# Attention on one core: V stationary with two heads in 64 columns each, the result channel-major and scaled by a spread weight, the branches added on GpSimd

## The chip, the cores and the metric

One core of one Trainium2 chip. The metric is the device time of one execution in microseconds.

## What is computed

The reference is a chain of two networks over one sequence of 512 tokens with 1024 channels, all in float32. The first block is a pooling mixer beside a bidirectional mLSTM. The second has two layers, each with an attention and a convolved feed-forward part. Layer 0 is an attention with three branches that are gated and added; layer 1 is a sliding-window attention with a learned sink. Cut to the attention:

```python
# layer 0 (nsa): 16 heads of 64, 4 key heads, gates from a sigmoid
o = gates[..., 0, None] * o_cmp + gates[..., 1, None] * o_slc + gates[..., 2, None] * o_win
return from_q_groups(o) @ w_o
# layer 1 (swa): 16 heads, 2 key heads, window 128, a sink in the denominator
m = jnp.maximum(jnp.max(s, axis=-1, keepdims=True), sink)
p = jnp.exp(s - m)
p = p / (jnp.sum(p, axis=-1, keepdims=True) + jnp.exp(sink - m))
```

With 512 tokens the selected branch takes every block and the window of the third branch covers the whole sequence, so both are causal softmax attentions, with keys and values of their own.

## The kernel before

The sequence stands in 4 tiles of 128 tokens (NT), the channels in 8 tiles of 128 (KT). A linear layer is done in three float32r products (high x high, low x high, high x low) by `channel_major`, tile after tile of weights: SyncE loads a tile into `raw`, ScalarE rounds it to `WH` (`high`), GpSimd subtracts to `WL` (the loop at L321), TensorE multiplies. The activations stand in `XH` and `XL`, channel-major. Each engine has its own instruction stream, in an order written out by hand; semaphores tie them.

Attention runs over units (c, pairs, m, i): i is the tile of 128 queries, c the first channel tile, pairs the number of channel tiles (two heads each), m the branch of layer 0 (0 selected, 1 window; SWA has m = 0 alone). `NSA_UNITS` has 48, `SWA_UNITS` 16. `key_tiles` gives the key tiles of a unit: i + 1 in NSA; 1 for i = 0 and 2 after in SWA. For each unit:

- TensorE, `score` (L1540, masks L1543 and L1544): two heads side by side in 64 rows of the array each, into banks 2 and 3 or 4 and 5;
- VectorE, `maxima` (L1126; in SWA L1129, L1131, L1133 with the sink): negated maximum of each row, signals `nmax`;
- ScalarE, `exps` (L583; in SWA L580 too): exponentials into `PE_`, signals `p_exp`;
- TensorE, `turn` (L1555): transposes into banks 6 and 7;
- `evac`: VectorE (L1141) and ScalarE (L594) copy one bank each to `PT_`;
- TensorE, `output` (L1572): the turned probabilities are the stationary operand, V with a column of ones and padding (96 columns) moves; the result is token-major, its 65th column is the sum of the row;
- VectorE, `output` (L1151 to L1156 in SWA, L1160 to L1166 in NSA): reciprocal of the sum, product with the gate, and product with the result, in NSA added to `OA`, which holds the compressed branch already.

The orders are: TensorE score(v + 2), turn(v + 1), output(v); VectorE maxima(v + 2), evac(v + 1), output(v); ScalarE exps(v + 1), evac(v). After the last unit `attention_out` turns `OA` to channel-major (L1593), ScalarE rounds it to `XH` (L608), VectorE subtracts to `XL` (L723), and `linear` multiplies by the output weights. GpSimd has nothing in the attention.

## Time and profile before

| what | value |
|---|---|
| median of 3 runs | 1830.36 us (1829.05 to 1831.05) |
| the profiled execution | 1830.13 us, its span 1828.3 us |
| TensorE matmul busy | 1692.8 us, 93% of the span |
| VectorE | 1047.2 us, 57% |
| ScalarE | 585.4 us, 32% |
| GpSimd | 575.0 us, 31% |
| chain that ended last | TensorE 78%, VectorE 15%, ScalarE 3% |
| mean granted TensorE clock | 0.974 of full speed |

NSA's attention lies at 654 to 828 us of the span, SWA's at 1315 to 1393. Rows are read so: start in us, length in us, engine, line, operation, what it writes and reads, shape, how many in a row were merged; in brackets how long the engine idled before it and what ended that. Engines: PE TensorE matmul, PEld its weight load, DVE VectorE, ACT ScalarE, POOL GpSimd. A float32 matmul shows as two passes, each with a weight load.

### The profile page before, as it was taken

How to read it: one execution, taken by the hardware profiler on the slowest of the kernel's cores; microseconds unless marked ns; L12 is line 12 of the kernel's file. 1: busy time of each engine (PE TensorE's matmuls, PEld its weight loads, DVE VectorE, ACT ScalarE, POOL GpSimd, SP SyncE). 2: the span in 40 equal slices, each digit the busy share in tenths (PEclk: the TensorE clock that was granted, in tenths of full speed). 3: DMA queues.
4: the chain of work that ended last, by engine and by line, in shares of the span. 5: the costliest groups of instructions: out<-in, count | busy, mean ns of one | idle time of the engine just before them, and what ended most of it. 6: DMA issues, size and time to landing. Idle time of an engine off the chain costs nothing.

```text
span 1828.3 us, 20608 instructions
## 1 busy us (share of the span) xinstructions
PE 1692.8 (93%) x8180; PEld 1339.7 (73%) x8180; DVE 1047.2 (57%) x1503; ACT 585.4 (32%) x926; POOL 575.0 (31%) x244
## 2 busy tenths in 40 slices
PE   5899998979988889999999999998899999999996
PEld 4678646557767767778788887886678788887885
DVE  6991224475896467762655555447864555556444
ACT  4212333344311344443322222224343322222223
POOL 2344301125432200003344443443301444444443
PEclk9999999999988999999999999999899999999998
DMA  6222201104221100001223222222201222232231
GB/s 228 72 92 92 81 1 35 35 23 179 81 75 52 47 13 1 1 1 69 81 92 104 93 96 88 93 95 90 82 1 35 81 100 97 92 104 92 81 103 47
DMA packets 37567, 133.75 MB, mean 73 GB/s; under 512 B 4560, under 2 KB 4960, under 8 KB 36960
## 3 DMA queue, kind: packets, MB, share of 16 engines
q1 hardware_dynamic: 34992, 123.22, 19.3%
q10 hardware_dynamic: 2480, 9.22, 1.4%
q8 instruction: 65, 1.06, 0.2%
q14 instruction: 30, 0.25, 0.0%
HBM read 130.33 MB, written 2.10 MB: 72 GB/s over the span
## 4 chain that ended last, share of the span: by engine, by line
PE 78%; DVE 15%; ACT 3%; issue 2%; POOL 1%; ACTq 0%; DMA 0%; DVEq 0%; POOLq 0%
PE ps L1313 15%; PE ps L1315 15%; PE ps L1314 15%; PE ps L1572 5%; PE ps L1612 4%; PE ps L1614 4%; PE ps L1613 4%; PE ps L1540 3%; PE ps L1555 3%; PE ps L1340 2%; DVE sb_arena L776 2%; DVE sb_arena L796 1%; DVE sb_arena L1004 1%; PE ps L1544 1%; PE ps L1414 1%
## 5 line engine op out<-in xcount | busy, mean ns | idle before, releaser
L323 POOL TENSOR_TENSOR sb_w_lo<-sb_raw,sb_w_hi 128x1024 fp32r<-128x1024 f32 x227 | 556.8, 2453 | 1215.8 <-ACT sb_w_hi L357 1215.8
L1313 PE MATMUL ps<-sb_x_hi,sb_w_hi 128*128 128x512 f32 x1464 | 583.9, 399 | 63.4 <-DVE sb_arena L983 17.2
L1314 PE MATMUL ps<-sb_x_lo,sb_w_hi 128*128 128x512 f32 x1464 | 576.3, 394 | 0.0
L1315 PE MATMUL ps<-sb_x_hi,sb_w_lo 128*128 128x512 f32 x1464 | 576.0, 393 | 0.0
L357 ACT CAST sb_w_hi<-sb_raw 128x1024 fp32r<-128x1024 f32 x227 | 238.7, 1052 | 724.1 <-PE ps L1315 540.7
L1313 PEld LDWEIGHTS ps<-sb_x_hi,sb_w_hi 128*128 128x128 f32 x1464 | 278.9, 190 | 136.8 <-issue 20.5
L1315 PEld LDWEIGHTS ps<-sb_x_hi,sb_w_lo 128*128 128x128 f32 x1464 | 278.9, 191 | 59.6
L1314 PEld LDWEIGHTS ps<-sb_x_lo,sb_w_hi 128*128 128x128 f32 x1464 | 279.3, 191 | 57.9 <-issue 1.5
L1200 DVE TENSOR_TENSOR sb_x_lo<-sb_arena,sb_x_hi 128x512 fp32r<-128x512 f32 x44 | 97.6, 2229 | 117.3 <-ACT sb_x_hi L633 117.3
L1612 PE MATMUL ps<-sb_x_hi,sb_w_hi 128*128 128x512 f32 x352 | 139.1, 395 | 8.7 <-DVE sb_x_lo L1200 8.7
L1613 PE MATMUL ps<-sb_x_lo,sb_w_hi 128*128 128x512 f32 x352 | 138.7, 394 | 0.0
L1614 PE MATMUL ps<-sb_x_hi,sb_w_lo 128*128 128x512 f32 x352 | 138.4, 393 | 0.0
L1208 DVE TENSOR_TENSOR sb_arena<-ps,sb_rstd 128x512 f32<-128x512 f32 x44 | 30.4, 692 | 165.7 <-PE ps L1315 165.3
L1212 DVE SCALAR_TENSOR_TENSOR sb_arena<-sb_arena,sb_cols 128x512 f32<-128x512 f32 x44 | 119.9, 2725 | 1.6
L583 ACT ACTIVATE sb_arena<-ps,sb_small 128x256 f32<-128x256 f32 (+3 forms) x192 | 81.8, 498 | 87.0 <-DVE sb_small L1126 86.9
L1572 PE MATMUL ps<-sb_arena 128*128 128x96 f32 x864 | 105.3, 274 | 0.0
L1572 PEld LDWEIGHTS ps<-sb_arena 128*128 128x128 f32 x864 | 101.8, 193 | 0.0
L1612 PEld LDWEIGHTS ps<-sb_x_hi,sb_w_hi 128*128 128x128 f32 x352 | 67.1, 191 | 23.3 <-issue 9.5
L628 ACT ACTIVATE sb_arena<-sb_arena 128x512 f32<-128x512 f32 x44 | 27.8, 633 | 171.8 <-DVE sb_arena L1214 171.8
L1540 PE MATMUL ps<-sb_arena 64*128 64x256 f32 (+3 forms) x384 | 74.5, 466 | 3.9 <-issue 3.9
L1614 PEld LDWEIGHTS ps<-sb_x_hi,sb_w_lo 128*128 128x128 f32 x352 | 67.2, 191 | 14.3
L1613 PEld LDWEIGHTS ps<-sb_x_lo,sb_w_hi 128*128 128x128 f32 x352 | 67.2, 191 | 14.1
(234 smaller groups left out, 1608.3 us busy)
## 6 DMA issues: line engine op xcount, KB each, us to landing
sb_raw<-in_w SPq DMA_DIRECT2D x227, 512.0 KB, 3.2
sb_resid<-in_x SPq DMA_DIRECT2D x8, 256.0 KB, 6.0
sb_arena<-in_cmp_w1k ACTq DMA_DIRECT2D x1, 2048.0 KB, 9.5
sb_arena<-in_cmp_w1v ACTq DMA_DIRECT2D x1, 2048.0 KB, 15.3
out<-sb_resid SPq DMA_DIRECT2D x8, 256.0 KB, 2.1
sb_arena<-in_pool_w ACTq DMA_DIRECT2D x1, 1024.0 KB, 5.2
sb_arena<-in_invc ACTq DMA_DIRECT2D x1, 1024.0 KB, 7.2
sb_arena<-in_wg ACTq DMA_DIRECT2D x1, 768.0 KB, 8.4
```

The costliest lines, as they stand in the source:

```text
L323: nc.gpsimd.tensor_tensor(WL[:, w % SPL], raw[:, w % RAW], WH[:, w % SPL].bitcast(F32), ALU.subtract).then_inc(tile_split, 1)
L357: nc.scalar.copy(WH[:, w % SPL], raw[:, w % RAW]).then_inc(hi_made, 1)
L1200: nc.vector.tensor_tensor(XL[:, f % 4], MID[:, f], XH[:, f % 4].bitcast(F32), ALU.subtract).then_inc(xl_ready, 1)
L1212: step.mark(nc.vector.scalar_tensor_tensor(CV[:, b], AP_[:, b, 1:1 + S], w[1], CV[:, b], ALU.mult, ALU.add))
L1313: mm(out, WH[:, s, k], XH[:, k], start=(k == 0), stop=False)
L1314: mm(out, WH[:, s, k], XL[:, k], start=False, stop=False)
L1315: ins = mm(out, WL[:, s, k], XH[:, k], start=False, stop=(k == KT - 1))
L1540: mm(s_[hh], QN[half, c + r, P * i:P * (i + 1)], K[half, k0:k0 + n], start=True, stop=False)
L1572: ins = mm(PS[:, v % 2, to:to + VN], PT_[:, v % 2, hh, p0:p0 + P], v_rows[0 if swa else m][:, at:at + VN], start=(n == 0), stop=(n == len( ...
L1612: mm(psum(k), WH[:, s, k], XH[:, x], start=(f == 0), stop=False)
L1613: mm(psum(k), WH[:, s, k], XL[:, x], start=False, stop=False)
L1614: ins = mm(psum(k), WL[:, s, k], XH[:, x], start=False, stop=(f == FT - 1))
```

## The change

- `output` on TensorE: V is stationary (128 x 64, no column of ones), the turned probabilities move. Each head has 64 columns of the array, so its result lands in 64 partitions and is channel-major. All pairs of a unit move in one matmul: 2 x key tiles matmuls of 128 x pairs columns.
- The sum of a row now comes from `accum_out` of each exponential. VectorE's new `weight` makes 1 / (sum + sink part), or 1 / sum times the gate, token-major.
- That weight is needed along the free axis, in 64 partitions each: TensorE spreads it, with the weight broadcast to 64 columns as the stationary operand and the identity moving (2 x pairs matmuls of 128 columns). ScalarE's new `copy_weight` brings it from PSUM to `WB`; VectorE's `output` is one product of the two, into `TO`.
- GpSimd's `attention_out` adds the compressed branch (`CO`) and both others in NSA, and makes `XH` and `XL` of each channel tile and query tile. It stands ahead of the weight split of tile 2 of each `_o` stage.
- The turning after the attention goes; TensorE waits for `o_done` of the last unit and, in the first output tile, for `merged` at each k.
- The compressed branch's `c_out` has the operands swapped too (8 matmuls of 128 columns in place of 4 of 256).

The diff, cut to its core (the old bodies of `output` and `attention_out` on VectorE and ScalarE are in the code above):

```diff
+MERGED = {"nsa_o": 3 * KT, "swa_o": NT * KT + 3 * KT}
...
-        VS, VW = carve(o + 10240, NT, NG, 65), carve(o + 11280, NT, NG, 65)
-
-        VN = 96
-        v_rows = [arena[:, o + 10240 + 1040 * m:o + 10240 + 1040 * (m + 1) + VN - 65] for m in range(2)]
-        v_pad = arena[:, o + 12320:o + 12352]
+        VS, VW = carve(o + 10240, NT, NG, DH), carve(o + 11264, NT, NG, DH)
         o1 = o + 12352
         CW1 = [carve(o1 + 4096 * i, 16, 2 * P) for i in range(2)]
-        OA = carve(o1, NT, 8, 2, DH)
+        CO = carve(o1, KT, S)
+        TO = [[carve(o1 + 4096 + 512 * u + 256 * m, 2, P) for m in range(2)] for u in range(2)]
...
+        WB = carve(o1 + 5120, 2, 2, P)
...
+            step = Steps(pool, o_step)
+
+            def attention_out(stage, units, v0, swa):
+
+                pool.wait_ge(tile_used, W0[stage])
+                if not swa:
+                    pool.wait_ge(cs_out, 2 * NT)
+                n, groups = (1 if swa else 2), len(units) // (1 if swa else 2)
+                for u in range(groups):
+                    c, pairs, m, i = units[n * u]
+                    t = TO[u % 2][0][:, 0:pairs]
+                    at = slice(P * i, P * (i + 1))
+                    pool.wait_ge(o_done, v0 + n * u + 1)
+                    if not swa:
+                        step.mark(nc.gpsimd.tensor_tensor(t, t, CO[:, c:c + pairs, at], ALU.add))
+                        pool.wait_ge(o_done, v0 + 2 * u + 2)
+                        step.wait()
+                        step.mark(nc.gpsimd.tensor_tensor(t, t, TO[u % 2][1][:, 0:pairs], ALU.add))
+                        step.wait()
+                    for r in range(pairs):
+                        step.mark(nc.gpsimd.tensor_copy(XH[:, c + r, at], t[:, r]))
+                        step.wait()
+                        nc.gpsimd.tensor_tensor(XL[:, c + r, at], t[:, r], XH[:, c + r, at].bitcast(F32), ALU.subtract
+                                                ).then_inc(merged, 1)
+
             for w in range(NW):
+                if w == W0["nsa_o"] + 2:
+                    attention_out("nsa_o", NSA_UNITS, 0, False)
+                if w == W0["swa_o"] + 2:
+                    attention_out("swa_o", SWA_UNITS, len(NSA_UNITS), True)
...
-                    nc.scalar.copy(OA[:, i, 4 * gp:4 * gp + 4].rearrange("p c a d -> p (c a d)"), psum(4 + gp)
+                    nc.scalar.copy(CO[:, 4 * gp:4 * gp + 4, P * i:P * (i + 1)], psum(4 + gp).rearrange("p (c t) -> p c t", t=P)
...
-                                                       bias=nmr[:, v % 4, hh, r:r + 1])
+                                                       bias=nmr[:, v % 4, hh, r:r + 1],
+                                                       accum_out=sums[:, v % 4, hh, r:r + 1])
...
+                def copy_weight(v):
+                    c, pairs, m, i = units[v - v0]
+                    act.wait_ge(o_mm, v + 1)
+                    if v >= 2:
+                        act.wait_ge(o_done, v - 1)
+                    nc.scalar.copy(WB[:, v % 2, 0:pairs], PS[:, v % 2, 2 * P:2 * P + P * pairs].rearrange("p (r q) -> p r q", q=P)
+                                   ).then_inc(w_copied, 1)
+
                 last = v0 + len(units)
                 exps(v0)
                 for v in range(v0, last):
                     if v + 1 < last:
                         exps(v + 1)
                     evac(v)
-
...
+                    if v > v0:
+                        copy_weight(v - 1)
+                copy_weight(last - 1)
...
+                def weight(v):
+                    c, pairs, m, i = units[v - v0]
+                    dve.wait_ge(p_exp, v + 1)
+                    total, out = sums[:, v % 4, :, 0:pairs], wn[:, v % 4, :, 0:pairs]
+                    inv = tot[:, :, 0:pairs]
+                    if v >= 4:
+                        dve.wait_ge(o_mm, v - 3)
+                    if swa:
+                        step.mark(nc.vector.tensor_tensor(inv, total, esk[:, v % 4, :, 0:pairs], ALU.add))
+                        step.wait()
+                        nc.vector.reciprocal(out, inv).then_inc(w_ready, 1)
+                    else:
+                        g = GT[:, i].rearrange("p (g r x) -> p g r x", g=NG, x=3)
+                        g = g[:, 2 * (c // 4):2 * (c // 4) + 2, c % 4:c % 4 + pairs, 1 + m]
+                        step.mark(nc.vector.reciprocal(inv, total))
+                        step.wait()
+                        nc.vector.tensor_tensor(out, inv, g, ALU.mult).then_inc(w_ready, 1)
+                    dve.wait_ge(w_ready, v + 1)
+
                 def output(v):
                     c, pairs, m, i = units[v - v0]
                     dve.wait_ge(o_mm, v + 1)
...
-
+                    u = (v - v0) // (1 if swa else 2)
+                    if u >= 2:
+                        dve.wait_ge(merged, chunks[u - 2])
+                    dve.wait_ge(w_copied, v + 1)
+                    nc.vector.tensor_tensor(TO[u % 2][m][:, 0:pairs], PS[:, v % 2, 0:P * pairs].rearrange("p (r q) -> p r q", q=P),
+                                            WB[:, v % 2, 0:pairs], ALU.mult).then_inc(o_done, 1)
+
+                chunks, done = [], NT * KT if swa else 0
+                for c, pairs, m, i in units:
+                    if m == (0 if swa else 1):
+                        done += pairs
+                        chunks.append(done)
                 last = v0 + len(units)
                 maxima(v0)
                 maxima(v0 + 1)
                 evac(v0)
                 for v in range(v0, last):
+                    weight(v)
                     if v + 2 < last:
                         maxima(v + 2)
                     if v + 1 < last:
                         evac(v + 1)
                     output(v)
-
-            def attention_out(stage, n0):
-                for c in range(KT):
-                    dve.wait_ge(oa_mm, n0 + c + 1)
-                    lo(stage, c, psum(2 + c % 6))
...
+                    if j == 0 and stage in MERGED:
+                        pe.wait_ge(merged, MERGED[stage] + k + 1)
+                    elif j == 0:
+                        pe.wait_ge(xh_ready, X0[stage] + k + 1)
+                        pe.wait_ge(xl_ready, X0[stage] + k + 1)
...
+                for c in range(KT):
+                    gp, r = c // 4, c % 4
+                    if i >= 1 and r == 0:
+                        pe.wait_ge(cs_out, 2 * (i - 1) + gp + 1)
+                    ins = mm(PS[:, 4 + gp, P * r:P * (r + 1)], BDV[:, gp, 2 * (c % 2):2 * (c % 2) + 2].rearrange("p r d -> p (r d)"),
+                             PTC[i % 2][:, c // 2], start=True, stop=True)
+                    if r == 3:
...
+                    pe.wait_ge(w_ready, v + 1)
+                    for r in range(pairs):
+                        for hh in range(2):
+                            mm(PS[DH * hh:DH * hh + DH, v % 2, P * (2 + r):P * (3 + r)],
+                                     wn[:, v % 4, hh, r:r + 1].broadcast_to([P, DH]), ident[:], start=True, stop=True)
                     js = key_tiles(i, swa)
...
+                    V = (VS, VW)[m]
+                    for n, j in enumerate(js):
+                        for hh in range(2):
+                            g = hh if swa else 2 * (c // 4) + hh
+                            pt = PT_[:, v % 2, hh, 0:P * pairs * len(js)].rearrange("p (r j q) -> p j r q", r=pairs, q=P)
+                            ins = mm(PS[DH * hh:DH * hh + DH, v % 2, 0:P * pairs].rearrange("p (r q) -> p r q", q=P), V[:, j, g],
+                                     pt[:, n], start=(n == 0), stop=(n == len(js) - 1))
                     ins.then_inc(o_mm, 1)
 
                 last = v0 + len(units)
...
                     if v + 1 < last:
                         turn(v + 1)
                     output(v)
-
-            def attention_out(stage, n0, units):
-                pe.wait_ge(o_done, units)
-                for c in range(KT):
-                    if c >= 6:
-                        pe.wait_ge(xl_ready, X0[stage] + c - 5)
-                    for i in range(NT):
-                        ins = nc.tensor.transpose(PS[:, 2 + c % 6, P * i:P * (i + 1)], OA[:, i, c].rearrange("p a d -> p (a d)"),
-                                                  ident[:])
-                    ins.then_inc(oa_mm, 1)
...
-            attention_out("nsa_o", 0, len(NSA_UNITS))
+            pe.wait_ge(o_done, len(NSA_UNITS))
```

## Rows read from the trace of the kernel before

**Rows 1.** Windows: busy us (count) of each engine, clock, DMA share.
```profile
core 0: us, PE busy (x) PEld busy (x) DVE busy (x) ACT busy (x) POOL busy (x), PEclk, DMA share, GB/s
760.00:818.50 58.50, 58.50 (x447) 45.61 (x446) 39.45 (x90) 26.73 (x48) 0.00 (x0) 1.00 0.00 1
...
1310.00:1320.00 10.00, 4.95 (x28) 3.00 (x28) 6.41 (x11) 3.28 (x4) 2.35 (x1) 0.62 0.21 70
```

**Rows 2.** Timeline of a unit with i = 1 in NSA, some engines left out.
```profile
700.19 1.23 DVE L1126 TENSOR_REDUCE sb_small<-ps 128x4 f32<-128x1024 f32 x1 [0.49 <-PE ps L1544]
...
700.80 1.92 PE L1572 MATMUL ps<-sb_arena 128*128 128x96 f32 x16
...
702.66 0.70 PE L1540 MATMUL ps<-sb_arena 64*128 64x256 f32 x4
702.76 0.18 DVE L1160 RECIPROCAL sb_small<-ps 128x4 f32<-128x4 f32 x1 [0.75 <-PE ps L1572]
702.89 0.60 ACT L594 COPY sb_arena<-ps 128x512 f32<-128x512 f32 x1
...
703.18 0.86 DVE L1166 SCALAR_TENSOR_TENSOR sb_arena<-ps,sb_small,sb_arena 128x64 f32<-128x64 f32 x4
...
703.29 0.28 PE L1544 MATMUL ps<-sb_masks,sb_identb 128*128 128x128 bf16 x2
...
707.00 0.92 PE L1540 MATMUL ps<-sb_arena 64*128 64x384 f32 x4
```

**Rows 3.** Timeline of units with i = 0, 2 and 3 in NSA, VectorE and ScalarE.
```profile
665.08 0.69 DVE L1126 TENSOR_REDUCE sb_small<-ps 128x4 f32<-128x512 f32 x1
...
666.82 0.39 ACT L594 COPY sb_arena<-ps 128x256 f32<-128x256 f32 x1
667.67 0.69 DVE L1126 TENSOR_REDUCE sb_small<-ps 128x4 f32<-128x512 f32 x1
...
742.82 0.96 DVE L1126 TENSOR_REDUCE sb_small<-ps 128x2 f32<-128x768 f32 x1 [0.26 <-PE ps L1544]
...
744.75 0.48 ACT L594 COPY sb_arena<-ps 128x384 f32<-128x384 f32 x1
...
745.86 0.96 DVE L1126 TENSOR_REDUCE sb_small<-ps 128x2 f32<-128x768 f32 x1 [0.25 <-PE ps L1544]
...
780.71 1.23 DVE L1126 TENSOR_REDUCE sb_small<-ps 128x2 f32<-128x1024 f32 x1 [0.46 <-PE ps L1544]
...
783.13 0.58 ACT L594 COPY sb_arena<-ps 128x512 f32<-128x512 f32 x1
...
784.63 1.23 DVE L1126 TENSOR_REDUCE sb_small<-ps 128x2 f32<-128x1024 f32 x1 [0.47 <-PE ps L1544]
```

**Rows 4.** Timeline of a unit with two key tiles in SWA, VectorE and ScalarE.
```profile
1361.92 1.23 DVE L1129 TENSOR_REDUCE sb_small<-ps 128x4 f32<-128x1024 f32 x1 [1.16 <-PE ps L1544]
...
1363.66 0.21 ACT L580 ACTIVATE sb_small<-sb_small 128x4 f32<-128x4 f32 x1 [2.43 <-DVE sb_small L1133]
1363.77 1.55 ACT L583 ACTIVATE sb_arena<-ps,sb_small 128x256 f32<-128x256 f32 x4
...
1365.19 0.60 ACT L594 COPY sb_arena<-ps 128x512 f32<-128x512 f32 x1
...
1366.48 1.22 DVE L1129 TENSOR_REDUCE sb_small<-ps 128x4 f32<-128x1024 f32 x1 [1.16 <-PE ps L1544]
```

**Rows 5.** GpSimd: timeline beside VectorE, and one line's durations in ns.
```profile
1294.71 2.40 POOL L323 TENSOR_TENSOR sb_w_lo<-sb_raw,sb_w_hi 128x1024 fp32r<-128x1024 f32 x1 [3.03 <-ACT sb_w_hi L357]
...
1295.05 2.62 DVE L983 SCALAR_TENSOR_TENSOR sb_arena<-sb_arena 128x512 f32<-128x512 f32 x1
...
L329 POOL TENSOR_TENSOR sb_arena<-sb_arena x8: 1263/1726/1735, 403.8 to 416.6; 128x512 f32<-128x512 f32 x8
```

**Rows 6.** Groups by line: busy us, mean ns, idle before.
```profile
L1155 DVE TENSOR_TENSOR sb_arena<-ps,sb_small 128x256 f32<-128x256 f32 x16 | 6.8, 424 | 0.6
```

**Rows 7.** Timeline of the end of NSA's attention, TensorE.
```profile
824.79 3.71 PE L1593 MATMUL ps<-sb_ident,sb_arena 128*128 128x128 f32 x32 [1.04 <-DVE sb_arena L1166]
...
828.26 0.48 PE L1313 MATMUL ps<-sb_x_hi,sb_w_hi 128*128 128x512 f32 x1
```

More of the change, by code:

```diff
@@ L62 @@
 NW = _w
[L65 to L66 removed]
+XST = [("in", 8), ("wo_pool", 8), ("wo_m", 8), ("nsa", 8), ("gu0", 8), ("down0", FT),
+       ("swa", 8), ("gu1", 8), ("down1", FT)]
 X0, _x = {}, 0
@@ L231, in build @@
         four = lambda at: small[:, at:at + 16].rearrange("p (v h r) -> p v h r", h=2, r=2)
-        nmx, nmr, rec = four(122), four(138), four(4)
+        nmx, nmr, wn, sums = four(122), four(138), four(4), four(20)
+        tot = small[:, 36:40].rearrange("p (h r) -> p h r", r=2)
         esk, ske = four(60), four(76)
@@ L283, in build @@
             sem(x) for x in ("cs_mm", "cs_arg", "cs_exp", "cs_norm", "cs_t", "cs_tout", "cs_o", "cs_out"))
-        s_mm, nmax, p_exp, pt_mm, pt_d, pt_a, o_mm, o_done = (
-            sem(x) for x in ("s_mm", "nmax", "p_exp", "pt_mm", "pt_d", "pt_a", "o_mm", "o_done"))
-        oa_mm = sem("oa_mm")
+        s_mm, nmax, p_exp, pt_mm, pt_d, pt_a, w_ready, w_copied, o_mm, o_done, merged = (
+            sem(x) for x in ("s_mm", "nmax", "p_exp", "pt_mm", "pt_d", "pt_a", "w_ready", "w_copied",
+                             "o_mm", "o_done", "merged"))
+        o_step = sem("o_step")
         qb_raw, qb_ready = sem("qb_raw"), sem("qb_ready")
@@ L601, in attention @@
                     evac(v)
-            def attention_out(stage, n0):
-                act.wait_ge(tile_used, W0[stage])
-                for c in range(KT):
-                    act.wait_ge(oa_mm, n0 + c + 1)
-                    nc.scalar.copy(XH[:, c], psum(2 + c % 6)).then_inc(xh_ready, 1)
+                    if v > v0:
+                        copy_weight(v - 1)
+                copy_weight(last - 1)
             def residual_squares(stage, q):
@@ L1145, in output @@
                     dve.wait_ge(o_mm, v + 1)
-                    o_ = PS[:, v % 2, 0:2 * pairs * VN].rearrange("p (h r x) -> p h r x", h=2, x=VN)
-                    inv, total, w = (rec[:, n, :, 0:pairs] for n in range(3))
-                    dst = OA[:, i, c:c + pairs].rearrange("p r h d -> p h r d")
-                    if swa:
-                        dve.wait_ge(p_exp, v + 1)
-                        step.mark(nc.vector.tensor_tensor(total, o_[:, :, :, DH], esk[:, v % 4, :, 0:pairs], ALU.add))
-                        step.wait()
-                        step.mark(nc.vector.reciprocal(inv, total))
-                        step.wait()
-                        nc.vector.tensor_tensor(dst, o_[:, :, :, 0:DH], inv.unsqueeze(3).broadcast_to([P, 2, pairs, DH]),
-                                                ALU.mult).then_inc(o_done, 1)
-                    else:
-                        g = GT[:, i].rearrange("p (g r x) -> p g r x", g=NG, x=3)
-                        g = g[:, 2 * (c // 4):2 * (c // 4) + 2, c % 4:c % 4 + pairs, 1 + m]
-                        step.mark(nc.vector.reciprocal(inv, o_[:, :, :, DH]))
-                        step.wait()
-                        step.mark(nc.vector.tensor_tensor(w, inv, g, ALU.mult))
-                        step.wait()
-                        for hh in range(2):
-                            for r in range(pairs):
-                                ins = nc.vector.scalar_tensor_tensor(dst[:, hh, r], o_[:, hh, r, 0:DH], w[:, hh, r:r + 1],
-                                                                     dst[:, hh, r], ALU.mult, ALU.add)
-                                if hh * pairs + r < 2 * pairs - 1:
-                                    step.mark(ins)
-                        ins.then_inc(o_done, 1)
@@ L1489, in c_out @@
                 pe.wait_ge(cs_tout, i + 1)
-                for n in range(4):
-                    if i >= 1 and n % 2 == 0:
-                        pe.wait_ge(cs_out, 2 * (i - 1) + n // 2 + 1)
-                    ins = mm(PS[:, 4 + n // 2, 256 * (n % 2):256 * (n % 2) + 256], PTC[i % 2][:, n],
-                             BDV[:, n // 2].rearrange("p r d -> p (r d)"), start=True, stop=True)
-                    if n % 2 == 1:
+                for c in range(KT):
[5 more added lines that the diff above has]
+                    if r == 3:
                         ins.then_inc(cs_o, 1)
@@ L1628, in _ @@
             attention(SWA_UNITS, len(NSA_UNITS), True)
-            attention_out("swa_o", KT, len(NSA_UNITS) + len(SWA_UNITS))
+            pe.wait_ge(o_done, len(NSA_UNITS) + len(SWA_UNITS))
             linear("swa_o")
```

27 lines of the change are left out of this document (1 added, 26 removed).

## The prediction

> **What bounds the kernel now.** The windows view comes first. In the middle of the first attention (760 to 818.5) TensorE is busy for all of the 58.5 us, VectorE for 39.45, ScalarE for 26.73 and GpSimd for none [rows 1]. So the attention stages run at TensorE's pace, and the other engines have slack there; the question of this change is whether they still have it afterwards.
>
> The unit is what repeats: a tuple (c, pairs, m, i) in `NSA_UNITS` (8 units of two pairs with i = 0, 8 of two pairs with i = 1, 16 of one pair with i = 2, 16 with i = 3) and in `SWA_UNITS` (4 with i = 0, 12 with i = 1 to 3, whose tiles have the shape of i = 1). The timeline gives each period from one row to the same row a unit later: 4.34 us for i = 1, by the score matmuls at 702.66 and 707.00 [rows 2]; 2.59, 3.04 and 3.92 for i = 0, 2, 3 by the reduces [rows 3]; 4.56 in SWA [rows 4].
>
> **TensorE's part of the change.** Output matmuls now: 16 passes from 700.80 to 702.66, 1.86 us for i = 1 (each float32 matmul is two passes), so 0.93, 1.40 and 1.86 for i = 0, 2, 3 with 8, 12 and 16 passes [rows 2]. Afterwards each unit has 2 x pairs matmuls that spread the weight (128 moving columns each) and 2 x key tiles that do the output (128 x pairs columns each), the two heads of a pair in different halves of the array's columns. The nearest row is `score`, whose two heads sit in different halves of the rows: the four passes of a pair take 0.70 us for 256 columns and 0.92 for 384 [rows 2]. So 128 columns more cost 0.22 us for both heads and both passes, which is what one head alone would take: halves of the array run side by side. A pair also has a fixed part: from 702.66 to the mask at 703.29 are 0.63 us, of which 0.44 stream, so 0.19 go to changing from whole array to halves. The change adds one such switch per unit, at most 0.2 us. New cost: i = 0: 0.44 spread + 0.44 + 0.2 = 1.08; i = 1: 0.44 + 0.88 + 0.2 = 1.52; i = 2: 0.22 + 0.66 + 0.2 = 1.08; i = 3: 0.22 + 0.88 + 0.2 = 1.30. TensorE would need 2.74, 4.00, 2.72 and 3.36 us for a unit, and 4.22 in SWA. If that were all, the gain would be -0.15 x 12 + 0.34 x 20 + 0.32 x 16 + 0.56 x 16 = 19.1 us.
>
> **The ring that takes over.** `output(v)` on VectorE now waits for `w_copied`, and `copy_weight(v)` stands in ScalarE's order behind `exps(v + 2)` and `evac(v + 1)`. `exps(v + 2)` waits for `nmax`, made by `maxima(v + 2)`. On VectorE, `weight(v + 1)` and `maxima(v + 3)` are queued behind `output(v)`. So one closed chain runs once per unit: maxima, exps, ScalarE's evac, copy_weight, VectorE's output, weight, next maxima. In the kernel before, VectorE's output waits for TensorE alone, and this ring doesn't exist. Its terms:
> - reduce start to ScalarE's evac start (maxima and exps): 2.70 us for i = 1 [rows 2], 1.74, 1.93 and 2.42 for i = 0, 2, 3 [rows 3], 3.27 in SWA [rows 4];
> - evac until ScalarE can start the next: its row less 0.10, since in SWA the 0.21 us exponent at 1363.66 is followed 0.11 later by the next [rows 4]: 0.29, 0.50, 0.38, 0.48, and 0.50 in SWA [rows 2 to 4];
> - copy_weight: 256 elements from PSUM took 0.39 [rows 3], 512 took 0.60 [rows 2], so 0.39 for two pairs and about 0.29 for one;
> - a hand-over, 0.05: 0.51 us lie between the end of SWA's reduce at 1363.15 and ScalarE at 1363.66, with two small VectorE operations (0.18 each, like the reciprocal [rows 2]) and three hand-overs [rows 4];
> - VectorE's output: one product of PSUM, 0.424 us for 256 elements [rows 6], in proportion 0.29 with a start-up share for 128;
> - weight: reciprocal and product, 0.42 from 702.76 to 703.18 [rows 2].
>
> Sums: i = 0: 1.74 + 0.29 + 0.39 + 0.05 + 0.42 + 0.42 = 3.31; i = 1: 4.48; i = 2: 3.36; i = 3: 3.95; SWA 5.05. Each is longer than TensorE's new need and than the old period, by 0.72, 0.14, 0.32, 0.03 and 0.49. Over 8, 8, 16, 16 and 12 units, with 0.72 for each of SWA's first four: 5.8 + 1.1 + 5.1 + 0.5 + 5.9 + 2.9 = 21.3 us slower, before the two unknown costs.
>
> **accum_out, inside the ring.** No row of before has a ScalarE operation with an accumulated output. There are 4 exponentials a unit with two pairs and 2 with one: 128 in NSA, 64 in SWA, 192. At the low end it is free (it can't make the exponential itself shorter). At the high end it is an instruction of its own that waits for the exponential to finish: 0.21 for a small one plus the lost overlap of 0.10, 0.31 us. As a small instruction that overlaps it costs 0.11 [rows 4]. I take 0.2, midway between these last two: 38.4 us; the ends are 0 and 59.5.
>
> **GpSimd's merge, inside the ring as well.** GpSimd was idle in these stages [rows 1] and now starts an add when `o_done` comes, just when VectorE turns to `weight`. The rows show what this does: GpSimd 1294.71 to 1297.11, and a VectorE operation with two SBUF operands that started at 1295.05 ends at 1297.67, 0.56 after GpSimd let go [rows 5]. The product in NSA's `weight` has two SBUF operands. GpSimd takes 1.263 at best for 512 elements and 2.40 for 1024 [rows 5], so about 0.69 for 256 and 0.41 for 128. The add ends 0.74 (0.46) us after VectorE's output, where the product would start at 0.23: a stall of 0.5 in 16 units and 0.2 in 32, 14.4 us. SWA has the sum with the sink first, before GpSimd starts, but the two small operations of `maxima` fall on the merge's third or fourth operation: 0.25 of at most 0.41, 16 times, 4 us. Together 18.4; the ends are 0 and the whole operations (11.0 + 13.1 + 6.6 = 30.7).
>
> The Trainium skill, SBUF — State Buffer, section Who interferes with whom, says that a VectorE instruction with two SBUF inputs contends with a GpSimd one that reads SBUF, and that the loser blocks for the whole instruction; the trace agrees [rows 5], and without that rule the 18.4 would be 0.
>
> GpSimd's own chain stays hidden: six operations for two units of i = 1, 2 x 0.69 + 4 x 0.41 = 3.0 us, against 8.7 or more. It stands ahead of the split of tile 2 of each `_o` stage, which is first wanted two tiles later.
>
> **The ends of the attention.** PE's 32 transposes go, with ScalarE's and VectorE's copies behind them: 824.79 to 828.26, 3.47 us on the path [rows 7], twice. The copy and product that now end a unit replace the reciprocal chain at about the same length. The last merge, three GpSimd operations of 0.41, ends about 1.5 us later, while the first tile still has seven k steps ahead of it. -7 us. The compressed branch (c_out) streams the same columns, and the dropped memsets are short ones in another stage: 0.
>
> **Sum.** 21.3 + 38.4 + 18.4 - 7 = 71.1 us on the profiled execution's own 1830.13: 1901.2. The median of the runs is 0.2 above that execution, so 1901.
>
> **Rivals.**
> A. The accumulated sum is nearly free and GpSimd doesn't bite: the ring alone, 21.3 - 7 = 14.3, 1844 to 1865 with up to 0.1 for each sum. For it: nothing in the trace prices the sum. Against: ScalarE would have to write a second output in no time. 0.09.
> B. Faster: the ring doesn't bind and TensorE stays the bound. 19.1 + 7 = 26.1 less: 1804. It decides at a ring below 4.34 for i = 1 and 3.04 for i = 2, 0.14 and 0.32 under my bare sums; it would need ScalarE and VectorE to overlap terms that wait for each other. 0.03.
> C. The clock. TensorE at half speed needs 8.0 us for i = 1 units, above the ring. At 1310 to 1320 it was busy for 4.95 of 10 us and the granted clock is 0.62 [rows 1]; after the change it works 60 to 73% of a unit. If all of both stages ran at 1.2 GHz: 0.9 x 12 + 2.2 x 20 + 1.5 x 16 + 2.2 x 16 = 114 more, 2015. Against it: the gaps are 1 to 2 us in each unit and work stands between them. 0.05.
> D. The column halves don't run side by side, so the change doesn't do what it says: output and spread double, to 1.98, 2.87, 1.97 and 2.42. TensorE then needs 3.64, 5.35, 3.61 and 4.48, still at or under the rings with their unknown costs (4.61, 5.78, 3.96, 4.55): 0 to 5 us more, 1901 to 1906, and 1865 in case A. It changes the time little, so it shares the forecast's chance. The Trainium skill, TensorE: Matmul & The Clock Gate, Part 3, says that a weight load overlaps running matmuls only when the row group differs, which column halves don't have; here the whole-array passes overlap their loads with one row group, so no run here shows that cost.
>
> **Chances.** The ring with a price on the sum 0.81, A 0.09, C 0.05, B 0.03, within 0.2% 0.02. The range goes from the ring with nothing on top, 1846, to all costs at their high ends, 21.3 + 59.5 + 30.7 - 7 = 104.5, about 1936. A measurement of this kernel tells about 0.2% (3.7 us) from no change: faster 0.03, same 0.02, slower 0.95.
>
> **What would show it.** After the change TensorE's busy share in the attention falls to 60 to 75%, with gaps ahead of `score` or `turn`; periods near 4.6, 5.8, 4.0, 4.5 and 6.1 us; VectorE's output waiting for ScalarE's copy, and ScalarE's exponentials waiting for maxima in every unit; the small product of `weight` at 0.4 to 0.7 instead of under 0.2 us; a row of its own for the accumulated sum, or longer exponentials. The forecast is wrong if TensorE stays gapless, if copy_weight is early, or if the granted clock drops inside the attention.

## The result and the profile after

The changed kernel takes 1879.76 us (median of 4 runs, 1876.44 to 1880.08) against 1830.63 for the kernel before: 1.0265 times as long, interval 1.0252 to 1.0277. That is 49 us slower, where +71 was forecast. The profiled execution has a span of 1878.3 us against 1828.3, 49.9 more before rounding, and this is the difference that the traces have to explain.

The page: the chain that ended last, then two groups with their idle time and what ended it.

```profile
PE 66%; DVE 19%; ACT 8%; issue 4%; POOL 1%; ACTq 0%; DVEq 0%; DMA 0%; POOLq 0%
...
L615 ACT ACTIVATE sb_arena<-ps,sb_small 128x256 f32<-128x256 f32 (+3 forms) x192 | 93.4, 497 | 104.5 <-DVE sb_small L1158 104.4
...
L1201 DVE TENSOR_TENSOR sb_arena<-ps,sb_arena 128x256 f32<-128x256 f32 (+1 forms) x64 | 22.9, 358 | 121.7 <-ACT sb_arena L634 121.7
```

VectorE's output (L1201) waited 121.7 us, all of it for `copy_weight` (L634), and the exponentials (L615) 104.4 us for the first attention's maxima (L1158). These are the two hand-overs of the forecast ring. The windows show what it does to TensorE, which was busy for all of 58.5 us before [rows 1] (columns as there):

```profile
core 0: us, PE busy (x) PEld busy (x) DVE busy (x) ACT busy (x) POOL busy (x), PEclk, DMA share, GB/s
676.00:720.00 44.00, 34.35 (x290) 21.29 (x288) 23.94 (x43) 22.26 (x90) 12.22 (x26) 1.00 0.00 1
...
780.00:858.00 78.00, 63.83 (x599) 41.82 (x599) 46.83 (x91) 37.42 (x109) 15.36 (x38) 1.00 0.01 1
...
1375.00:1430.00 55.00, 45.76 (x407) 29.73 (x409) 29.25 (x74) 27.77 (x111) 14.79 (x42) 1.00 0.01 1
```

No engine is full: TensorE has 78, 82 and 83%, no other over 60%. That is what a ring looks like. One round for i = 1 in the timeline, some rows left out (it answers to [rows 2]):

```profile
702.64 0.40 ACT L634 COPY sb_arena<-ps 128x256 f32<-128x256 f32 x1
...
703.18 0.42 DVE L1201 TENSOR_TENSOR sb_arena<-ps,sb_arena 128x256 f32<-128x256 f32 x1 [2.25 <-ACT sb_arena L634]
703.52 0.17 DVE L1189 RECIPROCAL sb_small<-sb_small 128x4 f32<-128x4 f32 x1
703.68 0.72 POOL L341 TENSOR_TENSOR sb_arena<-sb_arena 128x256 f32<-128x256 f32 x1 [4.63 <-DVE sb_arena L1201]
703.72 0.70 DVE L1191 TENSOR_TENSOR sb_small<-sb_small,sb_arena 128x4 f32<-128x4 f32 x1
704.46 1.23 DVE L1158 TENSOR_REDUCE sb_small<-ps 128x4 f32<-128x1024 f32 x1
...
704.57 0.66 PE L1599 MATMUL ps<-sb_ident,sb_small 128*64 128x128 f32 x8 [0.59 <-DVE sb_small L1191]
...
705.03 1.06 PE L1607 MATMUL ps<-sb_arena 128*64 128x256 f32 x8
...
705.72 0.47 ACT L615 ACTIVATE sb_arena<-ps,sb_small 128x256 f32<-128x256 f32 x1 [2.67 <-DVE sb_small L1158]
706.02 0.30 PEld L1571 LDWEIGHTS ps<-sb_arena 64*128 64x128 f32 x4 [0.39 <-issue]
...
706.09 0.19 ACT L615 ACTIVATION_READ_ACCUMULATOR sb_arena<-ps,sb_small 128x1 f32 x1
706.18 0.47 ACT L615 ACTIVATE sb_arena<-ps,sb_small 128x256 f32<-128x256 f32 x1
...
707.53 0.59 ACT L627 COPY sb_arena<-ps 128x512 f32<-128x512 f32 x1
708.00 0.40 ACT L634 COPY sb_arena<-ps 128x256 f32<-128x256 f32 x1
```

From reduce to evacuation 704.46 to 707.53, 3.07 us; evacuation to copy 0.47; copy to output 0.54 (702.64 to 703.18); output to reciprocal 0.34; reciprocal to the next reduce 0.94. They sum to 5.36, and copy to copy is 5.36: the ring is closed. Periods, from reduce to reduce, here and in the experiments below (i = 0, 1, 2, 3 and SWA with two key tiles; two numbers where units alternate), and the time of each attention from its first to its last reduce:

| kernel | i=0 | i=1 | i=2 | i=3 | SWA | NSA, us | SWA, us | median |
|---|---|---|---|---|---|---|---|---|
| before | 2.59 | 4.34 | 3.04 | 3.92 | 4.56 | 160.05 | 62.47 | 1830.6 |
| after | 4.15 | 5.35 | 3.77 | 4.35 | 5.38 | 197.98 | 75.59 | 1879.8 |
| e3, GpSimd waits | 3.61 | 4.82 | 3.49 | 4.08 | 5.38 | 182.06 | 75.08 | 1859.1 |
| e4, no sums | 3.79 | 4.99 | 3.59 | 4.18 | 5.02 | 187.03 | 69.92 | 1857.7 |
| e13, evacuation first | 3.88 | 4.87 | 3.39 | 3.87 | 4.90 | 181.00 | 69.80 | 1852.2 |
| e2, weight first | 3.23 | 4.40 | 3.09 | 3.68 | 5.13 | 163.94 | 71.73 | 1831.3 |
| e1, late output | 2.74/2.93 | 3.75 to 4.38 | 2.75/3.03 | 3.40/3.61 | 4.25/4.67 | 153.42 | 63.21 | 1814.6 |
| e12, e1 + e13 | 2.74 | 4.03 | 2.75 | 3.40 | 4.25 | 150.01 | 61.52 | 1809.3 |
| e14, e1 + e2 + e13 | 2.74 | 4.03 | 2.75 | 3.40 | 4.25 | 149.79 | 61.10 | 1806.6 |

Of the 49.9 us, NSA has 37.9 and SWA 13.1; what follows each attention, up to three k steps into the first linear tile, 0.7 and -0.6; the rest, with an earlier start of NSA, -1.2. The ends were forecast at -7. The end of NSA after, TensorE and the engines it waits for (before: [rows 7]):

```profile
857.22 1.84 PE L1607 MATMUL ps<-sb_arena 128*64 128x128 f32 x16
...
859.10 0.27 ACT L634 COPY sb_arena<-ps 128x128 f32<-128x128 f32 x1 [1.58 <-PE ps L1607]
...
860.94 1.95 PE L1607 MATMUL ps<-sb_arena 128*64 128x128 f32 x16
...
863.67 0.80 PE L1343 MATMUL ps<-sb_x_hi,sb_w_hi 128*128 128x512 f32 x1 [0.78 <-DVE sb_arena L1201]
```

```profile
core 0: us, PE busy (x) PEld busy (x) DVE busy (x) ACT busy (x) POOL busy (x), PEclk, DMA share, GB/s
...
853.00:858.00 5.00, 3.02 (x39) 2.60 (x37) 2.83 (x6) 2.67 (x7) 1.20 (x3) 0.94 0.00 0
858.00:864.00 6.00, 3.80 (x31) 3.03 (x29) 1.10 (x4) 0.53 (x2) 0.76 (x2) 0.50 0.01 3
864.00:868.00 4.00, 4.00 (x11) 3.12 (x11) 0.00 (x0) 0.00 (x0) 0.89 (x3) 0.55 0.00 0
```

The transposes are gone, but from 857.4 to 867.6 us the granted clock was 0.50, TensorE's lower level of 1.2 GHz, while the last two units ran one after another: their 16 output passes took 1.84 and 1.95 us, and the linear stage too began at half speed. At full speed such a group takes 1.04 us (e1, shown with e9 below).

### The profile page after: what moved, and what is told of

It is laid out like the page before. It is cut to its first block, busy times and chain, and to the rows that moved or that the text cites. A ratio compares the mean times of both kernels' runs of the same rounds, so it can differ in the third digit from the quotient of the medians.

```text
span 1878.3 us, 21441 instructions
## 1 busy us (share of the span) xinstructions
PE 1689.4 (90%) x8324; PEld 1303.8 (69%) x8324; DVE 1038.3 (55%) x1403; ACT 609.2 (32%) x1166; POOL 645.8 (34%) x420
## 4 chain that ended last, share of the span: by engine, by line
PE 66%; DVE 19%; ACT 8%; issue 4%; POOL 1%; ACTq 0%; DVEq 0%; DMA 0%; POOLq 0%
PE ps L1343 15%; PE ps L1345 15%; PE ps L1344 15%; PE ps L1637 4%; PE ps L1638 4%; PE ps L1639 4%; ACT sb_arena L615 4%; DVE sb_small L1158 2%; DVE sb_arena L811 2%; PE ps L1370 2%; ACT sb_arena L627 1%; DVE sb_arena L831 1%; DVE sb_small L1191 1%; DVE sb_arena L1036 1%; PE ps L1444 1%
## 5 line engine op out<-in xcount | busy, mean ns | idle before, releaser
L1344 PEld LDWEIGHTS ps<-sb_x_lo,sb_w_hi 128*128 128x128 f32 x1464 | 280.6, 192 | 59.1 <-issue 1.7
L615 ACT ACTIVATE sb_arena<-ps,sb_small 128x256 f32<-128x256 f32 (+3 forms) x192 | 93.4, 497 | 104.5 <-DVE sb_small L1158 104.4
L1586 PE MATMUL ps<-sb_ident,sb_arena 128*128 128x128 f32 x432 | 61.1, 282 | 39.6 <-ACT sb_arena L627 36.3
L1201 DVE TENSOR_TENSOR sb_arena<-ps,sb_arena 128x256 f32<-128x256 f32 (+1 forms) x64 | 22.9, 358 | 121.7 <-ACT sb_arena L634 121.7
L1586 PEld LDWEIGHTS ps<-sb_ident,sb_arena 128*128 128x128 f32 x432 | 47.3, 143 | 48.8 <-ACT sb_arena L615 46.3
```

The lines of the kernel that those rows point to most:

```text
L615: ins = nc.scalar.activation(PE_[:, v % 2, hh, n * r:n * (r + 1)], PS[:, 2 + 2 * (v % 2) + hh, n * r:n * (r + 1)], ACT.Exp, bias=nmr[:, v ...
L1344: mm(out, WH[:, s, k], XL[:, k], start=False, stop=False)
L1586: ins = nc.tensor.transpose(PS[:, 6 + hh, P * n:P * (n + 1)], PE_[:, v % 2, hh, P * n:P * (n + 1)], ident[:])
```

## The experiments

Two theories to begin with. The ring: one closed chain through ScalarE's copy and VectorE's output sets the period, and its terms add. The rival: TensorE itself has become slower (halves that don't run side by side, or the wait for the weight ahead of the spread).

**e1: the output on VectorE one unit later.** This opens the ring and leaves all work in place.

```diff
-                    output(v)
+                    if v > v0:
+                        output(v - 1)
+                output(last - 1)
```

> The changed kernel with one thing moved: VectorE's output(v) stands one unit later, behind maxima(v + 3) and evac(v + 2), so maxima no longer queues behind the wait for ScalarE's copy. Ring theory: the closed chain is cut and the unit falls to what TensorE needs, periods near 2.8, 4.0, 2.8 and 3.4 us for i = 0 to 3 (4.15, 5.35, 3.77, 4.35 in the changed kernel) and 4.2 to 4.8 in SWA (5.38); whole time 1805 to 1822 us, below the kernel before. Rival, TensorE is slower itself (its column halves run one after the other, or the change of array mode costs more than 0.2): moving a VectorE instruction does nothing, 1876 to 1884. Rival, GpSimd's contention alone: 1860 to 1866.

1814.64 us, ratio to before 0.9917 [0.9902, 0.9931]: 65 us back, and faster than the kernel before. TensorE's own work had not become slower. Stretches of i = 1 and i = 2 to 3:

```profile
core 0: us, PE busy (x) PEld busy (x) DVE busy (x) ACT busy (x) POOL busy (x), PEclk, DMA share, GB/s
680.00:700.00 20.00, 19.83 (x177) 12.57 (x176) 14.12 (x25) 13.28 (x50) 6.49 (x13) 1.00 0.01 2
760.00:800.00 40.00, 39.88 (x386) 25.99 (x380) 28.57 (x58) 24.16 (x70) 9.78 (x24) 1.00 0.01 2
```

**e2: the weight of the next unit ahead of the output,** so that two small operations leave the ring, and the GpSimd add no longer meets the product.

```diff
+                weight(v0)
                 for v in range(v0, last):
-                    weight(v)
...
                         evac(v + 1)
+                        weight(v + 1)
                     output(v)
```

> The changed kernel with weight(v + 1) ahead of output(v) on VectorE, where VectorE waits for ScalarE's copy anyway. Ring theory: weight's 0.94 us (two pairs), 0.66 (one pair) and 0.41 (SWA), with the stall by GpSimd in them, leave the ring: 16 x 0.94 + 32 x 0.66 + 16 x 0.41 = 42.7 less, about 1837 us (1831 to 1845), periods 3.2, 4.4, 3.1, 3.7 and 5.0. TensorE rival: unchanged, 1876 to 1884.

1831.28 us, ratio 1.0006 [0.9996, 1.0016]. The periods fell by 0.92, 0.95, 0.68 and 0.67 us, which is the row of reciprocal and product (0.94 for i = 1), and by 0.25 in SWA. Taking terms out of the ring shortens it by those terms. In SWA the two operations were 0.41 us of the ring (1413.18 to 1413.59 in the kernel after), so 0.16 came back, and the trace of e2 shows where:

```profile
1369.69 0.46 POOL L346 TENSOR_TENSOR sb_x_lo<-sb_arena,sb_x_hi 128x128 fp32r<-128x128 f32 x1
1369.85 0.31 DVE L1165 TENSOR_TENSOR sb_small<-sb_small 128x4 f32<-128x4 f32 x1
```

VectorE's small subtraction in `maxima` (two operands in SBUF) took 0.31 us in 12 of 16 units, and its row ends at 1370.16, GpSimd's at 1370.15; in the kernel after it took 0.16 in every unit. With the weight no longer between output and maxima, it comes early enough to meet GpSimd's last operation. The whole gain of e2 is 48.5 us where 42.7 were expected: in the profiled executions the attentions gave 37.9 and their ends 8.4.

**e3: GpSimd's adds of NSA also wait for the next weight.** The product then never meets an add.

```diff
                     pool.wait_ge(o_done, v0 + n * u + 1)
                     if not swa:
+                        pool.wait_ge(w_ready, v0 + 2 * u + 2)
...
                         pool.wait_ge(o_done, v0 + 2 * u + 2)
+                        pool.wait_ge(w_ready, min(v0 + 2 * u + 3, v0 + len(units)))
```

> The changed kernel, in NSA GpSimd's two adds also wait for w_ready of the next unit, so they start behind VectorE's small product. Contention theory: the product falls from 0.70 and 0.45 us to 0.16, 16 x 0.54 + 32 x 0.29 = 17.9 us less, about 1862 (1858 to 1867); the periods in NSA fall by 0.54 and 0.29, those of SWA stay. If the 0.70 us are the product's own time and not a stall: 1876 to 1884.

1859.07 us, ratio 1.0160 [1.0145, 1.0176], 20.7 less than after. The product in `weight`, by shape, from the groups by line (busy us, mean ns, idle before), first in the kernel after, then in e3:

```profile
L1191 DVE TENSOR_TENSOR sb_small<-sb_small,sb_arena 128x2 f32<-128x2 f32 x32 | 14.5, 452 | 1.1
...
L1191 DVE TENSOR_TENSOR sb_small<-sb_small,sb_arena 128x4 f32<-128x4 f32 x16 | 10.2, 636 | 0.5
```

```profile
L1194 DVE TENSOR_TENSOR sb_small<-sb_small,sb_arena 128x2 f32<-128x2 f32 x32 | 5.2, 161 | 1.1
...
L1194 DVE TENSOR_TENSOR sb_small<-sb_small,sb_arena 128x4 f32<-128x4 f32 x16 | 2.6, 165 | 0.5
```

NSA became 15.9 us shorter; SWA, where the edit does nothing, kept its period. The rest comes mostly from the two ends of the attentions, where the clock stayed at full speed in this kernel.

**e4: the exponentials without their sums.** `accum_out` is left out, and the sums are set to a constant once.

```diff
-                                                       bias=nmr[:, v % 4, hh, r:r + 1],
-                                                       accum_out=sums[:, v % 4, hh, r:r + 1])
+                                                       bias=nmr[:, v % 4, hh, r:r + 1])
```

> The changed kernel without accum_out; the row sums are a constant set once, so the softmax isn't divided by its sums (that part is left out). If each accumulator read costs the 0.09 us by which ScalarE's exponentials start further apart (0.455 against 0.36), 192 x 0.09 = 17.3 less, about 1862 us (1859 to 1867). If it cost the forecast 0.2: 38 less, 1841. If it is hidden: unchanged.

1857.65 us, ratio 1.0153 [1.0138, 1.0168], 22.1 less than after and just under the expected range. Periods fell by 0.36 for four exponentials and 0.17 to 0.18 for two: 0.09 each. NSA gave 10.95 us, SWA 5.67, together 16.6; the ends gave 5.7 us in the profiled execution, NSA's again at full clock. (That execution was the slowest of its four, and the stages outside the attention took 2.3 us more in it than in the one of after.)

**e13: ScalarE's evacuation ahead of the exponentials,** nothing else.

```diff
+                    evac(v)
                     if v + 1 < last:
                         exps(v + 1)
-                    evac(v)
```

> The kernel after with ScalarE's evacuation ahead of the exponentials and nothing else. By the ring (maxima, exponentials, evacuation, copy of the weight, output, weight, next maxima) this takes one evacuation out of each round, where the turn was long done: 0.28, 0.47, 0.37 and 0.48 us for i=0 to 3: 4.15, 5.35, 3.77, 4.35 become 3.9, 4.9, 3.4, 3.9 us, and 5.38 in the second attention 4.9. 8 x 0.28 + 8 x 0.47 + 16 x 0.37 + 16 x 0.48 + 4 x 0.28 + 12 x 0.47 = 26 us: 1853 us (1849 to 1860). If the evacuation is not on the ring (only the copy's wait for the output's passes on TensorE is): 1876 to 1882.

1852.16 us, ratio 1.0115 [1.0100, 1.0130]. Each period fell by the evacuation's share (0.27, 0.48, 0.38, 0.48, SWA 0.48), as expected to 0.05 us. With e2, e3 and e4 this makes four terms taken out of the ring one at a time. Each shortened the period by its own length, but for the weight of SWA in e2, where a new stall took 0.16 us back.

**e9: the passes of one column half after those of the other, on top of e1,** to see what their being side by side is worth.

```diff
-                    for n, j in enumerate(js):
-                        for hh in range(2):
+                    for hh in range(2):
+                        for n, j in enumerate(js):
```

> e1 (output on VectorE one unit late, 1814.6 us) with the loop over the two column halves outermost in TensorE's output, so that the passes of one half follow each other, in the spread of two-pair units and in all output passes. If passes in different column halves run side by side, this takes it away: in a unit of i=1 four pairs of spread passes at 0.109 and four pairs of output passes at 0.216 us become eight and eight in a row, 0.44 + 0.86 = 1.3 us more; i=0 0.44 + 0.43 = 0.87; i=2 six pairs at 0.109 = 0.65; i=3 eight, 0.87 (their spread keeps its order). 8 x 0.87 + 8 x 1.3 + 16 x 0.65 + 16 x 0.87 = 42 us in the first attention, 4 x 0.87 + 12 x 1.3 = 19 in the second, 61 in all on an engine that is the bound here: 1876 us (1865 to 1880). If the halves only load their weights ahead and the passes are not really side by side: the time of e1, 1812 to 1818.

1824.83 us, ratio 0.9973 [0.9963, 0.9984]: 10 us more than e1. Both expectations missed, the full cost and none. The output of a unit with i = 3 in the timelines, first e1, then e9, and then the windows of e9 for that line alone:

```profile
780.25 1.04 PE L1609 MATMUL ps<-sb_arena 128*64 128x128 f32 x16
```

```profile
781.57 1.53 PE L1609 MATMUL ps<-sb_arena 128*64 128x128 f32 x16
```

```profile
core 0: us, PE busy (x) PEld busy (x), PEclk, DMA share, GB/s
781.50:782.00 0.50, 0.43 (x4) 0.50 (x5) 1.00 0.00 0
782.00:782.36 0.36, 0.36 (x9) 0.36 (x8) 1.00 0.00 0
782.36:782.90 0.54, 0.54 (x10) 0.49 (x6) 1.00 0.00 0
```

The first passes start 0.109 us apart, alone; from 782.00 on two series run side by side, though the program has all of the second half behind the first; the last ones are alone again. These passes took 0.49 us longer where 0.87 was expected; the periods grew by 0.38 us for i = 3, 0.13 for i = 2, and 0.05 at most for i = 1, where the passes still went in pairs. The pairs always begin four passes before the first half is through: at the fifth pass of eight (i = 3), the third of six (i = 2, at 740.70), the first of four (i = 1, at 701.86). So halves do run side by side and this is worth time, and a distance of four passes between them doesn't prevent it. A record doesn't say which half it is, so whether the engine or the program's translation moved them is open. The Trainium skill, TensorE: Matmul & The Clock Gate, Part 3, says that matmuls start strictly in the program's order; this trace does not fit that, unless they were moved before they reached the engine.

**e8, e10 and e5: what is left in e1.** Every second unit of e1 is 0.2 to 0.3 us longer. The product is still held up by the add there, so the first guess was TensorE's wait for the weight. e8 moves the wait and the spread's loop of TensorE's `output` behind the output passes, e10 gives both adds e3's kind of wait (one unit later, since the output is), e5 is e1 with e2's edit. The core of e10:

```diff
+                        pool.wait_ge(w_ready, min(v0 + 2 * u + 3, v0 + len(units)))
...
+                        pool.wait_ge(w_ready, min(v0 + 2 * u + 4, v0 + len(units)))
```

> e1 with the spread of the weight behind the output passes of its unit on TensorE, the wait for w_ready with it. What is left in e1 of waits: every second unit is 0.2 to 0.3 us longer than the other (2.74 and 2.93, 2.75 and 3.03, 3.40 and 3.61 us), where VectorE's small product is held up by a GpSimd add (0.70 us) and TensorE waits for the weight. If that is the cause, the spread behind the output passes hides it: 4 x 0.19 + 8 x 0.28 + 8 x 0.21 + some at i=1 = about 5 us: 1809.5 us (1806 to 1813), units alike. If the long units have another cause (the copies, ScalarE's second copy), 1813 to 1818.

> e1 with both GpSimd adds of the first attention waiting for the next weight on VectorE as well, so that no add runs beside the small product (in the kernel after, this same edit brought 20.8 us on the ring). Off the ring the product's 0.54 us only delays every second spread: the same 5 us as with the spread behind, 1809.5 us (1806 to 1813), the product at 0.16 us in every unit. If the product's stall is not what TensorE waits for: 1813 to 1818.

> e1 with the weight of the next unit already computed ahead of the late output on VectorE (the order of e2 and of e1 together). Alone, e2 brought 48.5 us and e1 65.1. Both act on the same ring, so they don't add: with the ring off the path TensorE is the bound, and what is left is every second unit's wait for the weight, which comes earlier by a copy and an output here: 1811 us (1807 to 1817). If the two take away different waits and add up: under 1800.

1815.86, 1814.52 and 1814.17 us against 1814.64 for e1; none differs from it by more than the runs spread. e5 has all settled units of i = 1 at 4.03 us and NSA at 151.60 in the profiled execution, 1.8 shorter than e1, but its median doesn't show that. The guess fell: in e10 the product takes 162 and 165 ns and the periods are those of e1. What TensorE waits for is in e10's timeline, TensorE and then ScalarE:

```profile
740.73 0.28 PE L1580 MATMUL ps<-sb_masks,sb_identb 128*128 128x128 bf16 x2
741.11 0.84 PE L1591 MATMUL ps<-sb_ident,sb_arena 128*128 128x128 f32 x6
```

```profile
740.40 0.20 ACT L618 ACTIVATION_READ_ACCUMULATOR sb_arena<-ps,sb_small 128x1 f32 x1
740.49 0.48 ACT L630 COPY sb_arena<-ps 128x384 f32<-128x384 f32 x1
```

The turn (L1591) starts 0.14 us after ScalarE's evacuation (L630) ends at 740.97, and that evacuation stood behind both exponentials although the turn it copies (its row ends at 738.92) had been done for 1.57 us. This is a second ring, of two units: maxima, exponentials, evacuation, turn, output, scores.

**e12 and e14: the evacuation first** (the edit of e13), on e1 and on e5.

> e1 with ScalarE's evacuation of a unit ahead of the next unit's exponentials, not behind them. In the trace of the kernel with both GpSimd waits TensorE's turn of every second unit of i=2 stood still from 740.86 to 741.11 us, until ScalarE's evacuation behind the two exponentials had ended (740.49 + 0.48 = 740.97), with the products at 0.16 us. If this chain (maxima, exponentials, evacuation, turn, output, scores: one round in two units) is what is left, every unit now takes the shorter time: 4 x 0.19 + 8 x 0.28 + 8 x 0.21 + some 0.3 at three units of i=1, and in the second attention 6 x 0.35: 8 us, 1807 us (1803 to 1811). If TensorE's own work is what is left: 1813 to 1817. If the exponentials, now behind the turn, start later than the evacuation gives back: over 1818.

> The kernel before this one with the weight of the next unit ahead as well (the order of e5). Its units of i=1 were alike at 4.03 us in e5, against 3.75 to 4.40 in e1, though the whole took the same time. If the chain through ScalarE's evacuation is what is left in e5 too: 1806.5 us (1802 to 1811), level with the run before. If the weight's place still matters once the evacuation is ahead: under 1802 or over 1811.

1809.27 us, ratio 0.9884 [0.9868, 0.9901], and 1806.60, ratio 0.9872 [0.9857, 0.9887]. The alternation is gone in both. e14 in stretches of i = 1, i = 2 to 3 and SWA:

```profile
core 0: us, PE busy (x) PEld busy (x) DVE busy (x) ACT busy (x) POOL busy (x), PEclk, DMA share, GB/s
680.00:700.00 20.00, 20.00 (x180) 12.67 (x178) 12.51 (x26) 13.42 (x50) 7.22 (x16) 1.00 0.01 2
760.00:800.00 40.00, 40.00 (x398) 26.85 (x396) 27.39 (x60) 24.32 (x71) 9.94 (x24) 1.00 0.01 2
1330.00:1350.00 20.00, 20.00 (x192) 13.27 (x189) 13.93 (x35) 13.23 (x51) 6.30 (x18) 1.00 0.01 2
```

TensorE is the bound again. e14 has the lowest median here, 24 us under the kernel before; its runs (1806.21 to 1809.71) and those of e12 (1805.30 to 1809.95) overlap, so what the weight's place adds to e12 is not shown.

**e15: the control.** The kernel before with e13's order alone.

> The kernel before, without the change, with the one edit on ScalarE's order that brought 5 to 8 us to the changed kernel once its output was late: the evacuation ahead of the exponentials. It is the control for what the best version owes to the change. In the kernel before every period of a size is alike (4.34, 3.04, 3.92 us) and TensorE was busy for 20.00 of 20 us and 30.00 of 30 in stretches of i=2 and i=3, so TensorE's own work is the bound and the edit changes nothing: 1830.5 us (1827 to 1834), and the whole gain of the best version (24 us) belongs to the change with its two orders. If the same chain holds the kernel before as well: 1822 to 1827.

1828.81 us, ratio 0.9988 [0.9979, 0.9998]: at most 4 us, most likely 2. The periods are those of before, and in the profiled execution its attentions took 161.58 and 62.69 us, 1.5 and 0.2 longer than before, so these 2 us were not gained there. (One unit with i = 0 took 4.61 us there, where 2.66 had been before; the granted clock was 0.57 from 656 to 660.) So nearly all of e14's gain belongs to the change once its waits are out of the way; a later output alone was not tried on the kernel before. A product that reads output and weight both from PSUM, with no copy on ScalarE, was not tried.

## Why the prediction was right, and where its sizes were off

Forecast 1901 us in 1846 to 1936; measured 1879.8. The direction, the mechanism and the place of it were right. Two signs were off: the periods were forecast at 4.6, 5.8, 4.0, 4.5 and 6.1 us and were 0.15 to 0.7 shorter, and TensorE was busy for 78 to 83% where 60 to 75 had been given. The range itself was added up loosely: the terms give 1844 and 1935, where 1846 and 1936 were written. The sizes, against the two profiled executions:

| term | forecast | measured |
|---|---|---|
| ring without the unknown costs | +21.3 | +18.5 |
| sums of the exponentials | +38.4 | +16.6 |
| GpSimd against VectorE | +18.4 | +15.9 |
| ends of the two attentions | -7 | +0.1 |
| the rest | 0 | -1.2 |
| sum | +71.1 | +49.9 |

The second and third are what e4 and e3 took out of the stages (first to last reduce); the first is the 51.0 of both stages less these 32.5.

**The ring.** Taking the sums (0.36 or 0.18) and the stall (0.54 or 0.28) off the periods of after leaves 3.25, 4.45, 3.31, 3.90 and 5.02 us, against forecasts of 3.31, 4.48, 3.36, 3.95 and 5.05. Five sums of five or six rows each, all within 0.06. Single terms were less exact, and that their errors nearly cancel is luck. From copy to output it was 0.54 where copy and hand-over had been put at 0.44, and from output to reciprocal 0.34 where the whole 0.42 of the output had been taken: VectorE starts its next operation a little before the last one's row ends.

**The accumulated sum: the step that failed.** It was put midway between an overlapping instruction (0.11) and one that doesn't overlap (0.31). It is an instruction of its own:

```profile
L615 ACT ACTIVATION_READ_ACCUMULATOR sb_arena<-ps,sb_small 128x1 f32 x192 | 38.6, 201 | 0.0
```

At 201 ns each these are 38.6 us of busy time, almost the 38.4 of the forecast, but that isn't what they cost: they overlap. The next exponential starts at 706.18, 0.46 after the last at 705.72 and before the read has ended (706.09 + 0.19), and by e4 a read costs 0.36 / 4 = 0.09. The price that would have come near is the one from SWA's small instruction, which begins the next thing 0.11 later [rows 4]. It was the nearest row, and the midpoint between it and a worse case had no row behind it. This term was 22 us too high, as much as the whole forecast was (21); the ends (7 too low), the stall and the ring (2.5 and 2.8 too high) nearly cancel.

**GpSimd.** In NSA the stall was 0.54 and 0.29 per unit where 0.5 and 0.2 were forecast: the add starts 0.16 us after the reciprocal and takes 0.72 (0.45 for 128 elements), and the product's row ends with it, 704.42 against 704.40. In SWA the forecast 4 us were not there: its small operations took 0.15 to 0.18 us, without a stall. It was near: GpSimd's last operation ends at 1414.93 and the subtraction that reads two operands from SBUF starts at 1415.04. In e2 the two meet, and it is stalled by 0.15 us, as the prediction had feared. The rule that the prediction cited from the Trainium skill, SBUF — State Buffer, section Who interferes with whom, held: whoever had gone without it would have missed 16 us.

**The ends.** Without the clock's fall the forecast was near: in e3 the two stretches behind the attentions were 3.3 and 2.1 us shorter than before, 5.4 of the 7. In the profiled execution of after the clock took most of this back: NSA's end is 4.0 us longer than in e3, of which 1.7 are the two groups of output passes (1.84 and 1.95 against 1.04) and 1.8 the first three k steps (3.98 against 2.20). None of the eleven other changed kernels has a fall there, and this stretch is 3.1 to 4.6 us shorter than before in each. Rival C had the clock's fall, but inside the attentions, where it stayed at 1.00 but for SWA's first units, as before [rows 1]; the prediction gave their ends no clock at all.

**The rivals.** A (sum nearly free, no contention, 1844 to 1865) fell on both counts, though the sum was nearer to free than to its forecast. D fell: the passes of the two halves started 0.035 us apart, and the time from the first spread load of i = 1 (704.54) to the next score load (706.02) was 1.48 where 1.52 had been worked out. Nor did weight loads hold the passes up: in e9 passes of one half, each with a load of 0.137 us, start 0.109 us apart. B (TensorE stays the bound, 1804) is what the change gives when its waits are removed: e14 has 1806.6, with periods of 2.74, 4.03, 2.75, 3.40 and 4.25 us against the forecast needs of 2.74, 4.00, 2.72, 3.36 and 4.22. These were worked out from scores in row halves, before any column half had been seen.

## What to carry to other kernels

Before an edit that saves work on the engine that is the bound, draw the closed chain that its new hand-overs make, and sum it from rows: here 19 us less work on TensorE, by the prediction's count, came with a chain 0.4 to 1.6 us longer per unit than the old period. Such a chain is opened by order alone, on engines that work in order: consume a result one unit later (65 us here), and put what is long ready ahead of what has just been released (27 us alone, 5 to 8 more on top of the later output). For an operation that the trace doesn't show, the nearest row was a better price here than a middle between it and a worse case, and a busy time wasn't the price.

## What the runs showed of the hardware that was not expected

- A sum that an exponential gives off is read by an instruction of its own, 0.20 us long and overlapped: it costs 0.09 us (e4).
- Passes in the two column halves still ran in pairs where the program had them four apart, and half of them did with eight to a half (e9).
- Which small VectorE operation stalls beside GpSimd changes with the order: the subtraction of SWA's `maxima` took 0.16 us in the kernel after and 0.31 in e2, where only the weight had been moved.
- The granted clock at the ends of the attention differed between kernels with gaps that look alike. In the kernel after it fell at about 857.4, with TensorE busy for 3.02 of the 5 us from 853. In e3 it stayed:

```profile
834.00:839.00 5.00, 3.23 (x41) 2.68 (x41) 2.79 (x9) 2.28 (x7) 0.90 (x2) 1.00 0.00 0
839.00:843.30 4.30, 2.37 (x41) 1.92 (x36) 1.37 (x5) 0.93 (x3) 1.23 (x5) 1.00 0.01 4
```

  NSA's end was 4.0 us longer in the kernel after than in e3, and both ends together 5.5. SWA's end has a fall of 3.4 us in four more kernels (e8, e9, e10, e13). What decides it was not isolated.
